# A modulation vector moved from matmuls in the attention to VectorE sums in the first projections, and a later wait for x

### What is the reference?

```
mod = silu(c) @ w_mod + b_mod                 # w_mod is 2048 x 12288, f32
sa, ca, ga, sm, cm, gm = split(mod, 6)        # columns: sa 0, ca D, ga 2D, sm 3D, cm 4D, gm 5D; D = 2048
h = rmsnorm(x, w) * (1 + ca) + sa             # first norm; the same with c_ctx for the context rows
p = h @ w_in                                  # q, k, v, u, gates
mix = ((g_a * y_a) + (g_b * y_b)) @ w_o       # y_a: attention of 8 heads, y_b: pooled branch
x = x + ga * mix
x = x + gm * (relu((rmsnorm(x, w2) * (1 + cm) + sm) @ w_ff1) ** 2 @ w_ff2)
# then a block with two more mixers, a and b, which the change doesn't touch
```

### What does the change do?

Sums on VectorE now also give cm: its 16 blocks are loaded in the front (`SUMS_FRONT`: the unit after which each is loaded; 6 of them behind units 8 to 23, 10 behind units 24 to 31) and summed between the halves of a unit's low part (`split_and_sum`). TensorE turns each finished sum into columns with 4 matmuls against two columns of ones: three times in the front, the fourth time in the attention. The attention keeps the 16 conditions of sm, two per head, and turns a row into columns after every second head; VectorE's loop over the heads is written out. The wait for x moves from the start of wo to the first sum into x. At the step from wo to the MLP some transposes, normalised blocks and halves of units change places.

```diff
 CONDITIONS1 = 8
-COND = {"front": 0, "att": 32, "sums": 64, "mlp": 80}
+COND = {"front": 0, "att": 32}
+SUM = {"scale": 0, "sums": 16, "mlp": 32}
 CONDITIONS_FIRST = 8
-CONDITIONS_AT = [n for _ in range(3) for n in FRONT_CONDITIONS] + 8 * [0] + 32 * [1]
-CONDITIONS_UP, CONDITIONS_WO, CONDITIONS_MLP = (1, 3, 5, 7, 9, 11, 13, 15), (1, 2, 3, 5, 6, 7, 9, 10), (4, 6, 11, 13)
+CONDITIONS_AT = [n for _ in range(3) for n in FRONT_CONDITIONS] + 8 * [0] + HEADS1 * [0, 1, 0, 1]
...
+SUMS_FRONT = (8, 9, 15, 16, 17, 23, 24, 24, 25, 26, 27, 28, 28, 29, 30, 31)
+SCALE_COLUMNS = ((2, 7), (3, 1), (3, 7))
+SUMS_UP, SUMS_WO, SUMS_MLP = (1, 3, 5, 7, 9, 11, 13, 15), (1, 2, 3, 5, 6, 7, 9, 10), (4, 6, 11, 13)
+SUMS_LOADED = list(SUMS_FRONT) + [UNIT["up"] + i for i in SUMS_UP] + [UNIT["wo"] + i for i in SUMS_WO]
+SUMS_LOADED += [UNIT["mlp"] + 16 * e + i for e in range(4) for i in SUMS_MLP]
...
 for _u in range(UNITS):
-    LOADS += ["plain"] + CONDITIONS_LOADED.get(_u, 0) * ["mod"]
...
+    LOADS += ["plain"] + CONDITIONS_LOADED.get(_u, 0) * ["mod"] + SUMS_LOADED.count(_u) * ["sum"]
+LOAD_OF_UNIT, LOAD_OF_COND, LOAD_OF_SUM = ([n for n, kind in enumerate(LOADS) if kind == x] for x in ("plain", "mod", "sum"))
...
+                elif before[-1] == "mod":
                     sp.wait_ge(cond_used, before.count("mod"))
                 else:
-                    sp.wait_ge(cond_summed, before.count("mod") - COND["sums"])
+                    sp.wait_ge(cond_summed, before.count("sum"))
             to = raw[:, n % 4].rearrange("p k (c n) -> p (k c) n", n=P) if narrow else raw[:, n % 4]
...
+        def load_sum():
+            k, b = count["sum"] % 4, count["sum"] // 4
+            c0 = (4 * D, 2 * D, 5 * D)[b // 4] + b % 4 * NW
+            load("sum", a["w_mod"][k * 512:(k + 1) * 512, c0:c0 + NW])
...
-            act.wait_ge(modcol_ready, 1 + plus(CONDITIONS1, 1, h))
-            act.wait_ge(cond_used, plus(COND["att"] + 4, 4, h))
-            act.activation(modrow2, acc[:, 2, :], ACT.Copy).then_inc(modrow_ready, 1)
+            if h % 2:
+                act.wait_ge(modcol_ready, 1 + CONDITIONS1 + 3 + h // 2)
+                act.wait_ge(cond_used, COND["att"] + 2 * h + 2)
+                act.activation(modrow2, acc[:, 2, :], ACT.Copy).then_inc(modrow_ready, 1)
...
+            if g < 6:
+                split_halves(u0 + g, 1)
...
-            split(u0 + 2, 4, e, 16, loads)
+            split(u0 + 3, 3, e, 16, loads)
...
+        def sum_rows(total, c, k, tiles, i=None):
+            n = LOAD_OF_SUM[c]
+            if tiles[0] == 0:
+                dve.wait_ge(raw_in[n % 4], plus(16 * (n // 4 + 1), 80, i))
+            for kk in tiles:
+                kt = UK * k + kk
+                x = cflat[:, 2 * kt:2 * kt + 1]
+                if kt == 0:
+                    ins = dve.tensor_scalar(total, raw[:, n % 4, kk], x, None, ALU.mult)
+                else:
+                    ins = dve.scalar_tensor_tensor(total, raw[:, n % 4, kk], x, total, ALU.mult, ALU.add)
+                if kk < UK - 1:
+                    link(ins, i)
+            if tiles[-1] == UK - 1:
+                ins.then_inc(cond_summed, 1)
+                dve.wait_ge(cond_summed, plus(c + 1, 4, i))
+        def split_and_sum(u, *blocks):
+            for half in range(2):
+                split_halves(2 * u + half, 1)
+                for c, total in blocks if half else blocks[:1]:
+                    if c in (8, 12) and (half == 0 or c != blocks[0][0]):
+                        dve.wait_ge(modcol_ready, 1 + CONDITIONS1 + c // 4 - 1)
+                    sum_rows(total, c, c % 4, (2 * half, 2 * half + 1) if c == blocks[0][0] else range(UK))
...
-                split(8 * quarter + b + 2, 1)
+                u = 8 * quarter + b + 2
+                split_and_sum(u, *((c, scale_sum[c // 4 % 2]) for c, at in enumerate(SUMS_FRONT) if at == u - 1))
...
+                if (quarter, b) in SCALE_COLUMNS:
+                    g = SCALE_COLUMNS.index((quarter, b))
+                    dve.wait_ge(modcol_ready, 1 + CONDITIONS1 + g + 1)
+                    dve.tensor_copy(scale_cols[:, 4 * g:4 * g + 4], aux[:, 1, 0:8:2]).then_inc(modcol_taken, 1)
...
-            dve.wait_ge(modcol_ready, 1 + plus(CONDITIONS1 + 1, 1, h))
-            dve.tensor_copy(modcol[:, bass.ds(h * 8, 8)], acc[:, 3, 0:8]).then_inc(modcol_taken, 1)
-        with dve.Fori(0, HEADS1 - 1) as h:
-            end = looped(14, HEADS1 - 1)
-            head(h, h)
-            end()
-        head(HEADS1 - 1, None, last=True)
+            if h % 2:
+                dve.wait_ge(modcol_ready, 1 + CONDITIONS1 + 3 + h // 2 + 1)
+                if h == 1:
+                    dve.tensor_copy(scale_cols[:, 12:16], acc[:, 3, 8:16:2])
+                dve.tensor_copy(modcol[:, h // 2 * 8:h // 2 * 8 + 8], acc[:, 3, 0:8]).then_inc(modcol_taken, 1)
+        for h in range(HEADS1):
+            head(h, None, last=h == HEADS1 - 1)
...
-        dve.wait_ge(x_in, 16)
...
                 link(dve.tensor_tensor(gated_out, banks(n), bc(ga_b[:, cols].unsqueeze(1), [P, T, NW]), ALU.mult))
+                if n == 0:
+                    dve.wait_ge(x_in, 16)
                 dve.tensor_tensor(res3[:, :, cols], res3[:, :, cols], gated_out, ALU.add).then_inc(acc_freed, 1)
                 split_halves(2 * (u0 + 5) + 1, 1)
...
+        norm_rows(0, 0)
+        norm_rows(0, 1)
         split_halves(2 * UNIT["mlp"], 1)
-        for n in range(4):
-            norm_rows(0, n)
+        norm_rows(0, 2)
+        norm_rows(0, 3)
...
         for g in range(4, 8):
             build(BUILD["mlp"] + g, 2 * g, xhi, xlo, shift=True)
+            if g < 6:
+                split_halves(2 * UNIT["mlp"] + g, 1)
...
-            split(u0 + 2, 3, e, 16)
+            split(u0 + 3, 2, e, 16)
             split_with_condition(u0 + 5, 0)
...
+            if not last:
+                split(u0 + 18, 1, e, 16)
...
             for t in range(T):
-                for k in (2, 3):
-                    mm = multiply(u + k - 2, k, 4, bank0, 0, hi, lo, tile=tile, rows=(t,), used=t == T - 1)
+                for k, tiles in ((2, (0, 1, 2, 3)), (3, (0, 1)), (3, (2, 3))):
+                    if between is not None and (t, k, tiles[0]) == (T - 1, 3, 2):
+                        between()
+                    mm = multiply(u + k - 2, k, 4, bank0, 0, hi, lo, tiles=tiles, tile=tile, rows=(t,), used=t == T - 1)
...
+        def scale_columns(g, to):
+            if g == 0:
+                pe.wait_ge(ones2_set, 1)
+            pe.wait_ge(cond_summed, 4 * g + 4)
+            pe.wait_ge(modcol_taken, 1 + CONDITIONS1 + g)
+            for s in range(4):
+                mm = pe.matmul(to[:, 2 * s:2 * s + 2], scale_sum[g % 2][:, s * P:(s + 1) * P], ones2[:, :], start=True, stop=True)
+            return mm
...
+            if rows == shared and (quarter, b) in SCALE_COLUMNS:
+                scale_columns(SCALE_COLUMNS.index((quarter, b)), aux[:, 1, :]).then_inc(modcol_ready, 1)
...
-                condition(COND["att"] + k, k, acc[:, 2, :], h, 4, 8)
+                if k % 2:
+                    condition(COND["att"] + 2 * h + k // 2, 2 * (h % 2) + k // 2, acc[:, 2, :])
...
-            pe.wait_ge(modrow_ready, plus(CONDITIONS1 + 1, 1, h))
-            pe.wait_ge(modcol_taken, 1 + plus(CONDITIONS1, 1, h))
+            if h % 2 == 0:
+                continue
+            pe.wait_ge(modrow_ready, CONDITIONS1 + h // 2 + 1)
+            pe.wait_ge(modcol_taken, 1 + CONDITIONS1 + 3 + h // 2)
             if h < 4:
                 pe.wait_ge(y_ready, h + 1)
+            if h == 1:
+                scale_columns(3, acc[:, 3, 8:16])
             for s in range(4):
-                mm = pe.matmul(acc[:, 3, 2 * s:2 * s + 2], modrow2[:, s * P:(s + 1) * P], sel[:, P:P + 2],
-                               start=True, stop=True)
...
+        last_units(u0 + 14, 2 * ((g0 + 3) % 2), ghi, glo, mix_tile, between=lambda: turn_tiles(0, 0, 0))
...
-                    turn_pair(4 + 2 * k + n)
+                    if (k, n) != (1, 0):
+                        turn_pair(4 + k + n)
             for k in (2, 3):
                 built("mlp")(k)
-                multiply(u0 + k, k, 4, 2 * (g0 % 2))
+                for n in range(2):
+                    multiply(u0 + k, k, 4, 2 * (g0 % 2), tiles=(2 * n, 2 * n + 1))
+                    if (k, n) == (2, 0):
+                        turn_pair(7)
```

More of the change, by code:

```diff
@@ L163, in dit_kernel @@
     sel = sb("sel", [P, P + 2])
+    ones2, scale_cols = sb("ones2", [P, 2]), sb("scale_cols", [P, KT])
     tab = sb("tab", [P, 768])
@@ L182, in dit_kernel @@
     posf, ang, angk, invf = (v3(big[:, 3584 + 16 * n:3600 + 16 * n], ROT) for n in range(4))
+    scale_sum = (big[:, 2304:2816], big[:, 2816:3328])
     scale_ctx, shift_ctx = big[:, 3648:3664], big[:, 3664:3680]
@@ L296, in dit_kernel @@
     head_sq = sem("head_sq")
-    cond_summed, ones_set = sem("cond_summed"), sem("ones_set")
+    cond_summed, ones_set, ones2_set = sem("cond_summed"), sem("ones_set"), sem("ones2_set")
```

(118 more changed lines are left out.)

7 lines of the change are left out of this document (removed).

### Where does the old version spend its time?

The page is one execution under the profiler, slowest core; times in us unless marked ns, Lnnn a source line. Parts: engine busy times, 40 slices in busy tenths (PEclk is TensorE's granted clock), DMA queues, the critical chain, the costliest instruction groups (busy, mean ns, idle before and its releaser), DMA issues.

```text
span 2409.4 us, 30849 instructions
## 1 busy us (share of the span) xinstructions
PE 2319.0 (96%) x12120; PEld 1869.1 (78%) x12120; DVE 1460.0 (61%) x2171; ACT 1075.2 (45%) x1598; POOL 66.8 (3%) x90
## 2 busy tenths in 40 slices
PE   4999999999997989999999999999999999999998
PEld 1777786766776878888888888778888887788977
DVE  2344455666687766666655555664577545568875
ACT  3443324444433364444444444454555454456654
POOL 2000000111000000000000000000000000000000
PEclk9999999999998999999999999999999999999999
DMA  9755645677777747666665556555434565433233
GB/s 318 255 195 189 212 155 192 227 261 246 275 268 270 274 151 251 225 234 239 235 218 182 184 192 192 164 177 183 158 123 133 182 228 190 143 123 93 96 128 123
DMA packets 234709, 474.84 MB, mean 197 GB/s; under 512 B 7625, under 2 KB 10033, under 8 KB 233313
## 3 DMA queue, kind: packets, MB, share of 16 engines
q1 hardware_dynamic: 230736, 456.16, 56.1%
q0 software_dynamic: 3536, 16.94, 2.0%
q10 hardware_dynamic: 320, 0.13, 0.0%
HBM read 471.10 MB, written 2.10 MB: 196 GB/s over the span
## 4 chain that ended last, share of the span: by engine, by line
PE 87%; DVE 5%; DMA 4%; issue 2%; ACT 2%; SPq 0%; DVEq 0%; POOLq 0%; POOL 0%; ACTq 0%
PE acc L1742 23%; PE acc L1744 23%; PE acc L1743 23%; DMA raw<-in_w_mod 3%; PE acc L2151 2%; PE acc L2153 2%; PE acc L2154 2%; PE acc L2195 1%; PE turn L2209 1%; PE acc L1776 1%; DVE wlo L1026 1%; PE aux L2229 1%; ACT whi L561 1%; PE turn L1815 1%; DMA raw<-in_w_o 1%
## 5 line engine op out<-in xcount | busy, mean ns | idle before, releaser
L1026 DVE TENSOR_TENSOR wlo<-raw,whi 128x1024 fp32r<-128x1024 f32 x674 | 820.6, 1224 | 753.1 <-ACT whi L561 737.8
L561 ACT ACTIVATE whi<-raw 128x1024 fp32r<-128x1024 f32 x674 | 708.8, 1059 | 1002.2 <-PE acc L1744 852.0
L1742 PE MATMUL acc<-whi,xhi 128*128 128x512 f32 x1536 | 614.1, 400 | 20.5 <-DVE wlo L1026 12.3
L1744 PE MATMUL acc<-whi,xlo 128*128 128x512 f32 x1536 | 602.5, 392 | 0.0
L1743 PE MATMUL acc<-wlo,xhi 128*128 128x512 f32 x1536 | 601.8, 392 | 0.0
L1742 PEld LDWEIGHTS acc<-whi,xhi 128*128 128x128 f32 x1536 | 290.8, 189 | 103.1 <-issue 31.7
L1744 PEld LDWEIGHTS acc<-whi,xlo 128*128 128x128 f32 x1536 | 290.4, 189 | 62.4
L1743 PEld LDWEIGHTS acc<-wlo,xhi 128*128 128x128 f32 x1536 | 291.1, 190 | 58.4 <-issue 0.5
L1742 PE MATMUL acc<-whi,hhi 128*128 128x512 f32 x512 | 201.5, 394 | 2.0 <-DVE hlo L1047 2.0
L1744 PE MATMUL acc<-whi,hlo 128*128 128x512 f32 x512 | 199.4, 389 | 0.0
L1743 PE MATMUL acc<-wlo,hhi 128*128 128x512 f32 x512 | 199.3, 389 | 0.0
(11 more groups left out here) (323 smaller groups left out, 2409.9 us busy)
## 6 DMA issues: line engine op xcount, KB each, us to landing
raw<-in_w_ff SPq DMA_DIRECT2D x128, 1024.0 KB, 5.2
raw<-in_w_mod SPq DMA_DIRECT2D x96, 1024.0 KB, 7.5
raw<-in_w_in SPq DMA_DIRECT2D x64, 1024.0 KB, 5.6
raw<-in_b_w_in SPq DMA_DIRECT2D x45, 1024.0 KB, 5.0
raw<-in_a_w_in SPq DMA_DIRECT2D x36, 1024.0 KB, 5.1
raw<-in_w_o SPq DMA_DIRECT2D x16, 1024.0 KB, 5.4
raw<-in_a_w_out SPq DMA_DIRECT2D x16, 1024.0 KB, 5.1
raw<-in_b_w_out SPq DMA_DIRECT2D x16, 1024.0 KB, 5.0
```

The source lines that it names most:

```text
L561: act.activation(whi[:, k % 2, on], raw[:, n % 4, on], ACT.Copy).then_inc(hi_ready, 1)
L1026: dve.tensor_tensor(wlo[:, k % 2, on], raw[:, LOAD_OF_UNIT[k] % 4, on], whi[:, k % 2, on].bitcast(F32), ALU.subtract)\
L1742: pe.matmul(bank, hi[:, tile(kt), tok], w_hi, start=kt == k_first, stop=False, skip_group_check=True)
L1744: mm = pe.matmul(bank, lo[:, tile(kt), tok], w_hi, start=False, stop=kt == k_first + UK * k_units - 1, skip_group_check=True)
```

### How long did it take before?

| what | value |
| --- | --- |
| time, median of 3 | 2412.52 us (2411.67 to 2413.63) |
| profiled execution, its own time | 2411.18 us |
| its span in the profile | 2409.4 us |
| TensorE busy | 2319.0 us, 96% |
| VectorE busy | 1460.0 us, 61% |
| ScalarE busy | 1075.2 us, 45% |
| chain that ended last | PE 87%, DVE 5%, DMA 4%, issue 2%, ACT 2% |
| matmuls L1742, L1743, L1744 in that chain | 23%, 23%, 23% |
| HBM read | 471.10 MB, 196 GB/s over the span |

### What did the forecast say?

TensorE was taken to set the pace where the change acts, with work on VectorE free while the low parts stay in time. The terms: 2412.5 - 17 - 10 - 1.5 + 5 = 2389 us, between 2379 and 2400.

### What happened to the run time?

The kernel needs nearly the same time, 0.27% less.

The kernel became faster by a quarter of what I forecast: 2406.16 us median of 10 runs (2401.43 to 2408.21) against 2412.36 us (2407.95 to 2416.81), a ratio of 0.9973 with a 95% interval of 0.9963 to 0.9982. The profiled execution took 2408.21 us.

The account below looks back on a forecast made before the run.

Parts of the forecast that it names:

- Half of the conditions leave the attention: 17 us: Attention: 16 of TensorE's 32 conditions go; all 32 take 34.1 us, so 17 us are saved.
- The sums make TensorE wait 5 us in the front: Front's last quarter: eight to ten sums nearly fill VectorE and traffic rises, giving 5 us of new waits on TensorE.
- work given to VectorE costs nothing as long as the low parts stay in time: Front: TensorE sets the pace, so the sums, 48 us in all on VectorE, cost nothing while low parts are in time.
- Three quarters take the sums freely: Front up to the third quarter: VectorE is half idle (38.12 of 80 us) and takes sums of 3 us apiece freely.
- VectorE's order makes the front wait: Front: all 48 us of sums on TensorE's path against 28.5 us of gains, giving 2432 us; chance of slower 0.02.
- The clock was priced only in wo: In wo, 720 to 780 us: clock of 0.88, 1 us gained for it beside 9 us of idle time.
- The turns of sums into columns cost nothing: Matmuls that turn rows into columns stay as many as before, so nothing is gained or lost there.
- The wait for x: 10 us: In wo: moving VectorE's 10.6 us wait behind the first units returns 9 us of TensorE's idle time, 1 us for clock.
- The step to the MLP: 1.5 us: Step from wo to the MLP, losing 2.6 us of 20: transposes put between matmuls give 1.5 us back.

### Why was the prediction right or wrong?

The forecast was 2389 us, within 2379 to 2400; measured were 2406.16 against 2412.36 us. The direction was right. The size was not, and one term of the sum carries that.

- *Half of the conditions leave the attention: 17 us.* Right. The 256 matmuls took 34.1 us, the 128 that are left take 17.1. The attention became 19.3 us shorter; 2.9 us of that is a wait for VectorE that stood just behind its start; a wait of 3.0 us for VectorE now stands just ahead of it, in the front.
- *The sums make TensorE wait 5 us in the front.* This is the step that failed. The front took 391.6 us against 364.6, 27.0 us more. The prediction held that work given to VectorE costs nothing as long as the low parts stay in time. It counted VectorE's busy time against the length of each quarter, saw the traffic rise, and found room everywhere but in the last quarter. The counts were sound (VectorE's busy time rose by 45.2 us over the kernel, against 48 counted) and beside the point; that a block holds its buffer until it is summed was no term of the sum. All blocks pass through four buffers in one fixed order, and a buffer that holds a block for a sum is not free until VectorE has summed it. The load queue stood behind the sums 16 times, 134.8 us in all, where it had before stood behind low parts, and blocks that TensorE needs came late. TensorE's named waits in the front rose from 4.2 to 19.1 us, those for blocks of w_mod from 4.2 to 10.7.
- *The main cause, with its number.* With all sixteen loads and all of VectorE's time kept, but each buffer free as soon as its block had landed (the sums then read a table), the front took 373.7 us and the kernel 2390.62 us (0.9902 of before, where the change is at 0.9973). So 17.9 of the front's 27.0 us come from holding the buffers: 9.7 us of TensorE's idle time and 8.2 us of busy time. With the sums cut to one column the front took 377.6 us, with the blocks not loaded 375.8, with neither 372.5: either half of the pair can be taken away, and most of the loss goes. Differences of some 4 us between these fronts mean nothing: two profiles of the front before, in kernels that differed only in where x is awaited much later, took 364.6 and 368.7 us, and two of the changed front 391.6 and 389.2.
- *Three quarters take the sums freely.* Wrong as well, for the same reason. From 222 to 302 us, with VectorE busy for 42.6 of 80 us, TensorE was idle for 4.2 us against 0.9, all of it in waits for blocks of w_mod. At 133 us, where the first sums lie, a load could start only when the sum ahead of it was done, at 136.84 us, although VectorE had been idle for 3.46 us shortly before: the sum stood behind a low part in its order. With the buffers free on landing that load started at 124.84 us. The prediction did name as a rival that VectorE's order makes the front wait, but tied it to a VectorE without slack in all quarters; it needs no such thing.
- *The clock was priced only in wo.* In the front TensorE's busy time grew by 12.0 us, of which 2.8 us are new matmuls and the rest goes with a granted clock of 0.97 against 1.00. After the 3.3 us of waiting that ended at 142.1 us the granted clock was 0.51 for 6.1 us, 3.0 us lost; of TensorE's two levels, 1.2 and 2.4 GHz, that is the lower. The Trainium skill, TensorE: Matmul & The Clock Gate, Part 1 (What's actually happening), says that a gate passes part of the clock's pulses according to how busy the array has been; by that rule the trace agrees: the clock fell to 0.51 behind the wait and was back at 1.00 from 150 to 160 us, after steady work.
- *The turns of sums into columns cost nothing.* Nearly: their number is the same, but three of the four new ones are now in the front (24 matmuls of 128 by 2, 2.8 us), and the attention's first transposes wait 3.0 us for VectorE's copy of the third set. The front with neither loads nor full sums, 372.5 us against 364.6 before, holds these 5.8 us; the 2.1 us that are left are within what two profiles differ by.
- *The wait for x: 10 us.* Right in kind, too large. Moved alone in the kernel before it made the stretch of up and wo 7.1 us shorter and the kernel 2406.92 us against 2413.41; put back in the changed kernel it made the stretch 6.5 us longer in the profile, but the median of nine runs, 2406.86 us against 2413.28 before, was no slower than the change; why not is open. The rest of TensorE's idle time stayed (7.9 of 60 us in the window from 720 to 780 us), with the loads at 298 GB/s. The change as a whole (6.2 us by the medians) gained no more than this one line does in the kernel before (6.5 us).
- *The step to the MLP: 1.5 us.* What lies behind the MLP's last transpose by rows became 2.9 us shorter, in all profiles that have the change (1545.5 to 1548.8 us) against the two that don't (1551.7 and 1551.8). It was undersized; which of the moved pieces gives it wasn't tried.

The sum as it came out in the profiles: +27.0 - 19.3 - 7.9 - 2.9 = -3.1 us, against -23.5 forecast. The medians differ by 6.2 us; the profiled execution of after, at 2408.21 us, is the slowest of its ten.

Could traffic have been the cause? With the buffers free on landing the same loads ran at 248 GB/s over the front, against 234 with the change, and 17.9 of the 27.0 us were gone. The Trainium skill, DMA: Bandwidth & Descriptors, Specifications, gives about 358 GB/s as HBM's limit per core, a stack's 716 divided by two cores. This trace, with one core running, shows 384 GB/s over 10 us after a gap, above that figure; here the measurement decides.

### What carries over to other kernels?

Before work is given to an engine with idle time, ask what it holds while it waits its turn. In a ring of buffers filled in one order the slowest reader sets when every later block is asked for, also those of other engines, and neither busy shares nor GB/s show that. The load queue's own waits name who holds the buffers, but their length is not the cost: behind sums cut to one column the queue still stood for 121.8 us, against 134.8 behind the full ones, and the front was 14.0 us shorter. The cost shows where TensorE waits for a block whose load had to start late: one such load started at 136.86 us with the buffer held and at 124.84 us with it free on landing. The reader need not be busy for that; where its work on the block stands in its order is enough. When a change mixes a trade with a repair, as here the sums with the later wait for x, time the repair alone first.

### What did the runs show of the hardware that I had not expected?

A queue of loads that stood still caught up at 384 GB/s over 10 us, against 235 GB/s in the same window before; the kernel before reached 368 GB/s from 100 to 110 us.

What a stall costs behind it in clock differed between two profiles of the same front: after 3.3 us of waiting the granted clock was 0.51 over 6.1 us, 3.0 us lost, and after 3.2 us of waiting at the same place, with only the later wait for x put back, it was 0.62 over 4 us and then 1.00, 1.5 us lost.
